# A mixture-of-experts block in which the second expert call's norm, queries and first head are issued during the end of the first call, with a bound on gathers under way

### What does this kernel compute?

```python
def peer_ffn(x, w_q, sub_keys, u_emb, v_emb):            # per chunk xc of 128 tokens
    q = (xc @ w_q).reshape(128, 8, 2, 128)               # 8 heads, two halves
    s = jnp.einsum('thid,hikd->thik', q, sub_keys)       # 128 keys per half
    s1, i1 = lax.top_k(s[:, :, 0], 16)
    s2, i2 = lax.top_k(s[:, :, 1], 16)
    cand = s1[..., :, None] + s2[..., None, :]           # 256 candidates a head
    cidx = i1[..., :, None] * 128 + i2[..., None, :]
    top_s, pos = lax.top_k(cand, 16)
    eidx = take_along_axis(cidx, pos)
    u = u_emb[eidx]                                      # 16 rows of 16384 x 1024, per head and token
    hid = gelu(einsum('td,thkd->thk', xc, u))
    return einsum('thk,thkd->td', softmax(top_s) * hid, v_emb[eidx])

# the end of first_block's loop over layers
h = h + mod[:, 2] * mix
xn2 = modulate(rms_norm(h, norm2_g[l]), mod[:, 3], mod[:, 4])
h = h + mod[:, 5] * peer_ffn(xn2, ...)
if not last:                                             # hc was hc + mod_c[2] * mix_c
    cn2 = modulate(rms_norm(hc, norm2_g[l]), mod_c[3], mod_c[4])
    hc = hc + mod_c[5] * peer_ffn(cn2, ...)
```

### What was edited?

After the change the context mixer's slots end at 468. During the last v rows of the first call, VectorE takes the context norm, TensorE transposes and computes the queries of the second call between the weighted sums (the first transposes at slot 496, a query every second slot from 498, what is left after slot 511), and VectorE ranks the first head before it adds the last sum of the first call. The gathers of the second call wait, buffer by buffer, for the last sums of the first. Layer 1's first norm runs beside the first 40 slots of the second call and its projections over the other 472. In all three calls a gather is issued only when the sixth before it has landed. Code that only moves into functions, and the transposes' first bank, are cut here.

```diff
--- before.py
+++ after.py
@@ -26,7 +26,9 @@
 PEER_HEADS, TOPK = 8, 16
 STEPS = 2 * PEER_HEADS
 RING, LAG = 16, 2
+FLIGHT = 6
 RING_BESIDE = 10
+AHEAD = 40
 PART, PARTS = 32, 8
...
+    def late(self, program):
+
+        for share in program:
+            yield (AHEAD + (512 - AHEAD) * share) / 512
 
     def ahead_prep_pe(self, pe):
-        self.after(pe, "peer00")
-        self.modulated_pe(pe, "norm10", lambda i: self.merged[:, i, :], 2)
-        self.end(pe, "ahead ready")
+        src = [self.tmp[:, 2 * i:2 * i + 2, :].rearrange("p a b -> p (a b)") for i in range(2)]
+        for k in range(KC):
+            yield (21 + 2 * k) / 512
+            if not k:
+                pe.wait_ge(self.act, "peer01", "q out", 15)
+                pe.wait_ge(self.dve, "norm10", "scaled", 1)
+            if k >= 3:
+                pe.wait_ge(self.dve if k % 2 == 0 else self.act, "norm10", "emptied", k - 3)
+            for t in range(2):
+                ins = pe.e.transpose(self.ps[:, 5 + k % 3, t * P:(t + 1) * P], src[t][:, k * P:(k + 1) * P], self.ident[:, :])
+            pe.inc(ins, "norm10", "turn", k)
+
...
         self.norm_act(act, "norm10", [0, 1])
-        self.modulated(act, "norm10", 1, (0,), self.aheadT())
-        self.end(act, "ahead ready")
+        for k in range(0, KC, 2):
+            yield (22 + 2 * k) / 512
+            self.ahead_empty(self.act, k)
 
     def ahead_prep_dve(self, dve):
-        self.after(dve, "peer00")
-        self.mod_columns_dve(dve, 1)
-        self.rstd_dve(dve, "norm10", [0, 1], lambda i: self.merged[:, i, :])
-        self.modulated(dve, "norm10", 1, (0,), self.aheadT())
-        dve.wait_ge(self.taps_in, "taps", 1)
-        self.end(dve, "ahead ready")
+        s = self.small[:, 8:10]
+        yield 6 / 512
+        dve.wait_ge(self.act, "norm10", "squares")
+        dve.inc(dve.x.tensor_scalar(s, s, 1.0 / D, EPS, ALU.mult, ALU.add), "norm10", "mean")
+        yield 18 / 512
+        dve.wait_ge(self.pool, "norm10", "rstd")
+        for i in range(2):
+            dst = self.tmp[:, 2 * i:2 * i + 2, :].rearrange("p a b -> p (a b)")
+            dve.inc(dve.x.tensor_scalar(dst, self.h[:, i, :], self.small[:, 8 + i:9 + i], None, ALU.mult), "norm10", "scaled", i)
+        for k in range(1, KC, 2):
+            yield (22 + 2 * k) / 512
+            self.ahead_empty(self.dve, k)
 
     def ahead_prep_pool(self, pool):
+        yield 16 / 512
         self.norm_pool(pool, "norm10", 2)
-        self.end(pool, "ahead ready")
 
     def ahead_sp(self, sp):
         proj_w, conv_w = self.ahead_w()
...
     def ahead_pe(self, pe):
+        yield from self.ahead_prep_pe(pe)
+        yield from self.late(self.ahead_turns_pe(pe))
+
+    def ahead_turns_pe(self, pe):
...
-                pe.wait_ge(self.act, "peer01", "q out", 15)
+                pe.wait_ge(self.act, "norm10", "emptied", 6)
+                pe.wait_ge(self.dve, "norm10", "emptied", 7)
...
-                               ("mix", 27, [dve] * 4)], 16, 500)
+                               ("mix", 27, [dve] * 4)], 16, 468)
...
                 dve.wait_ge(self.pe, name, "mix", c, i)
                 self.side_empty(dve, dve.x.tensor_tensor(t, self.ps[:, self.side_bank(name, "mix", n), :], v["row"][:, cols], ALU.mult), name, "mix", n)
                 dve.inc(dve.x.tensor_tensor(hh, hh, t, ALU.add))
+        dve.mark(name, "mixed")
...
-    def peer_sp(self, sp, l, stream, row):
+    def peer_sp(self, sp, l, stream, row, behind=None):
         name = f"peer{l}{stream}"
         keys = self.peer_views()["keys"]
         for c in range(4):
             if c == 1:
                 sp.wait_ge(self.dve, f"norm2{l}{stream}", "normed")
                 self.keys_in.inc(sp.e.dma_start(keys, self.d["keysT"][l]), name, "keys")
-                self.load_row(sp, 0, row(5), name, "gate")
+        if behind:
+            sp.wait_ge(self.dve, behind, "summed", 1)
+        self.load_row(sp, 0, row(5), name, "gate")
...
+    def peer_first_pe(self, pe, l, stream, behind=None):
+
+
+        name, p = f"peer{l}{stream}", self.peer_views()
+        yield 0
+        pe.wait_ge(self.dve, f"norm2{l}{stream}", "normed")
+        self.transposed_pe(pe, f"{name} xT", lambda t: self.merged[:, t, :], 2, *((3, 5) if behind else ()))
+        pe.wait_ge(self.act, f"{name} xT", "turned", 3)
+        for i in range(16):
+            yield (1 + i) / 2
+            self.peer_query_pe(pe, name, p, i)
+            if i == 1:
+                if behind:
+                    pe.wait_ge(self.dve, behind, "diag", PARTS - 1)
+                self.peer_scores_pe(pe, name, p, 0)
+            elif i == 5:
+                self.peer_scores_pe(pe, name, p, 1)
+
+    def peer_pe(self, pe, l, stream, behind=None):
...
@@ -1844,6 +1896,8 @@
                 pe.wait_ge(self.dve, name, "diag", part)
                 if part == 4:
                     pe.wait_ge(self.dve, name, "summed", 0)
+                elif part == 0 and behind:
+                    pe.wait_ge(self.dve, behind, "summed", 1)
...
+    def summed_dve(self, dve, name, p, tile, h, t):
+
         dve.wait_ge(self.row_in[0], "row", name, "gate")
...
-
-    def peer_dve(self, dve, l, stream, ahead=False):
+        dve.mark(name, "out", tile)
+
+    def peer_first_dve(self, dve, l, stream, behind=None):
+
         name, p = f"peer{l}{stream}", self.peer_views()
-        dve.wait_ge(self.pe, f"{name} xT", "turn", 3)
-        if ahead:
+        if behind:
             dve.inc(dve.x.memset(self.bc[:, 5, BANK:BANK + SEQ + 2], 0.0))
-        for a in range(2):
-            dve.inc(dve.x.memset(p["diag"][a], 0.0))
+        else:
+            dve.wait_ge(self.pe, f"{name} xT", "turn", 3)
+            for a in range(2):
+                dve.inc(dve.x.memset(p["diag"][a], 0.0))
         alone(self.route_dve(dve, l, name, p, 0))
+
+    def peer_dve(self, dve, l, stream, then=None):
...
-                    self.summed_dve(dve, name, p, 0, self.h[:, 2 * stream, :])
-        self.summed_dve(dve, name, p, 1, self.h[:, 2 * stream + 1, :])
-
-    def peer_pool(self, pool, l, stream):
+                    self.summed_dve(dve, name, p, 0, self.h[:, 2 * stream, :], self.merged[:, 0, :])
+        if then:
+            then()
+        self.summed_dve(dve, name, p, 1, self.h[:, 2 * stream + 1, :], self.tmp[:, 2:4, :].rearrange("p a b -> p (a b)"))
...
+            elif behind and at < ring_behind:
+                last = max(n for n in range(len(order)) if n % ring_behind == at)
+                pool.wait_ge(self.pe, behind, "sum", order[last][1] // 2)
+            elif behind:
+                pool.wait_ge(self.pe, "ctx", "mix", 1, 1)
+            if at >= FLIGHT:
+                pool.wait_ge(self.gathered[(at - FLIGHT) % ring], name, *order[at - FLIGHT])
             if kind == "u":
                 if e % TOPK == 0:
                     pool.wait_ge(self.dve, name, "experts", e // TOPK)
...
-        self.ahead_prep_sp(sp)
-        self.peer_sp(sp, 0, 1, self.mod_row(0, 1))
+        sp.wait_ge(self.pe, "peer00", "scores", STEPS - 1)
+        sp.wait_ge(self.dve, "ctx", "mixed")
+        self.norm_sp(sp, "norm201", (3, 4, 5), self.d["norm2_g"][0:1, :], self.mod_row(0, 1, 3))
+        self.taps_in.inc(sp.e.dma_start(self.small[:, 288:312].rearrange("p (k t) -> p k t", t=3), self.d["conv_w"][1]), "taps", 1)
+        self.peer_sp(sp, 0, 1, self.mod_row(0, 1), "peer00")
...
-        together(self.peer_pe(pe, 0, 0), [(0, 1, self.ctx_pe(pe.beside()))])
-        self.end(pe, "peer00")
-        self.ahead_prep_pe(pe)
-        self.after(pe, "ahead ready")
-        together(self.peer_pe(pe, 0, 1), [(0, 512, self.ahead_pe(pe.beside()))])
+        alone(self.peer_first_pe(pe, 0, 0))
+        together(self.peer_pe(pe, 0, 0), [(0, 1, self.ctx_pe(pe.beside())), (496, 500, self.peer_first_pe(pe, 0, 1, "peer00"))])
+        together(self.peer_pe(pe, 0, 1, "peer00"), [(0, 512, self.ahead_pe(pe.beside()))])
...
-        self.end(act, "peer00")
-        self.ahead_prep_act(act)
-        self.after(act, "ahead ready")
+        act.wait_ge(self.dve, "ctx", "mixed")
         self.norm_act(act, "norm201", [2, 3])
-        together(self.peer_act(act, 0, 1), [(0, 512, self.ahead_act(act.beside()))])
...
-        together(self.peer_dve(dve, 0, 0), [(0, 1, self.ctx_dve(dve.beside()))])
-        self.end(dve, "peer00")
-        self.ahead_prep_dve(dve)
-        self.after(dve, "ahead ready")
-        self.norm_dve(dve, "norm201", [2, 3], xn, (3, 4, 5), True)
-        together(self.peer_dve(dve, 0, 1, True), [(0, 512, self.ahead_dve(dve.beside()))])
+
+        def then():
+            self.norm_dve(dve, "norm201", [2, 3], xn, (3, 4, 5), True)
+            self.mod_columns_dve(dve, 1)
+            dve.wait_ge(self.taps_in, "taps", 1)
+            self.peer_first_dve(dve, 0, 1, "peer00")
+
+        self.peer_first_dve(dve, 0, 0)
+        together(self.peer_dve(dve, 0, 0, then), [(0, 1, self.ctx_dve(dve.beside()))])
```

(98 more changed lines are left out.)

### Where does the old version spend its time?

How to read it: one execution, slowest core, us unless ns; L and a number is a source line. 1 busy time by engine, 2 the same in 40 slices (tenths; PEclk the granted TensorE clock), 3 DMA queues, 4 the chain that set the end, 5 groups by cost and what they waited for, 6 DMA issues and landing times.

```text
span 4237.6 us, 28473 instructions
## 1 busy us (share of the span) xinstructions
PE 3282.7 (77%) x10226; PEld 1383.9 (33%) x10226; DVE 1964.6 (46%) x4413; ACT 378.3 (9%) x923; POOL 1545.7 (36%) x1607
## 2 busy tenths in 40 slices
PE   8989879767988877678878879787456656796776
PEld 3463334422442325322222213445011111144343
DVE  0051043767766644656766422345666665212131
ACT  1000041011000001000000010131000000002121
POOL 0010000455665652566666600002566666400000
PEclk9989999887999998889989989998788887898888
DMA  4134414887999996899999964216899999832322
GB/s 181 60 119 181 157 70 167 330 309 286 409 409 401 401 369 264 337 394 401 410 410 409 395 253 156 91 60 255 304 362 361 370 363 368 323 122 80 123 81 80
DMA packets 257129, 1125.38 MB, mean 266 GB/s; under 512 B 29552, under 2 KB 34672, under 8 KB 237788
## 3 DMA queue, kind: packets, MB, share of 16 engines
q0 software_dynamic: 221184, 805.40, 49.4%
q1 hardware_dynamic: 32380, 312.82, 19.0%
q10 hardware_dynamic: 3424, 5.34, 0.3%
HBM read 1117.06 MB, written 6.40 MB: 265 GB/s over the span
## 4 chain that ended last, share of the span: by engine, by line
PE 45%; DVE 20%; DMA 14%; POOL 7%; issue 5%; another core or an unknown queue 5%; ACT 2%; SPq 1%; DVEq 0%; ACTq 0%; POOLq 0%
PE ps L228 15%; DVE big L1994 8%; DMA big<-in_u,xT 7%; POOL big L2025 7%; PE ps L1854 5%; DMA big<-in_v,xT 4%; PE ps L587 4%; PE ps L1793 4%; PE ps L342 4%; DMA w<-in_w_in 2%; PE ps L599 1%; PE ps L527 1%; PE ps L1412 1%; PE ps L1330 1%
## 5 line engine op out<-in xcount | busy, mean ns | idle before, releaser
L1854 PE MATMUL ps<-big,bc 128*32 128x512 f32 x3072 | 1056.1, 689 | 339.5 <-DMA big<-in_v,xT 254.0
L1994 DVE CUSTOM_DVE_ANT_0 big<-big,ps 128x1024 f32<-128x1024 f32 x768 | 921.7, 1214 | 270.8 <-DMA big<-in_u,xT 221.7
L2025 POOL DMA_INDIRECT big<-in_u,xT x768 | 731.1, 952 | 650.4 <-issue 200.6
L2025 POOL DMA_INDIRECT big<-in_v,xT x768 | 732.0, 953 | 383.9 <-issue 203.6
L228 PE MATMUL ps<-w,xT 128*128 128x512 f32 x1408 | 623.2, 605 | 19.6 <-DMA w<-in_w_in 13.1
L1854 PEld LDWEIGHTS ps<-big,bc 128*32 128x32 f32 x3072 | 194.2, 118 | 1076.6 <-DMA big<-in_v,xT 535.8
L228 PEld LDWEIGHTS ps<-w,xT 128*128 128x128 f32 x1408 | 272.5, 194 | 365.9 <-issue 353.5
L342 PE MATMUL ps<-w,small 128*2 128x512 f32 x384 | 183.2, 633 | 41.0 <-DMA w<-in_w_mod 40.3
L467 POOL TENSOR_TENSOR small<-small 128x32 f32<-128x32 f32 (+1 forms) x8 | 33.2, 4155 | 486.2 <-DVE small L438 334.8
L1793 PE MATMUL ps<-tmp,w 128*128 128x256 f32 x768 | 180.0, 396 | 13.5 <-issue 11.3
L587 PE MATMUL ps<-w,xT 128*128 128x512 f32 x384 | 172.9, 610 | 17.3 <-DMA w<-in_w_in 15.5
(11 more groups left out here) (296 smaller groups left out, 3114.7 us busy)
## 6 DMA issues: line engine op xcount, KB each, us to landing
w<-in_w_in SPq DMA_DIRECT2D x58, 2048.0 KB
w<-in_w_mod SPq DMA_DIRECT2D x24, 2048.0 KB
w<-in_w_conv SPq DMA_DIRECT2D x24, 1536.0 KB
w<-in_peer_wq SPq DMA_DIRECT2D x12, 2048.0 KB
w<-in_w_out SPq DMA_DIRECT2D x10, 2048.0 KB
w<-in_conv_out_w SPq DMA_DIRECT2D x6, 2048.0 KB
big<-in_u,xT POOLq DMA_INDIRECT x768
big<-in_v,xT POOLq DMA_INDIRECT x768
```

The lines of the kernel that those rows point to most:

```text
L1854: ins = pe.e.matmul(self.ps[32 * g:32 * g + 32, 2 + half, :], p["diag"][part % 2][:, 256 * g + 32 * m:256 * g + 32 * m + 32], p["ring"][:, ...
L1994: dve.inc(dve.e.tensor_tensor_reduce(out=row, in0=row, in1=p["xc"], scale=1.0, scalar=0.0, op0=ALU.mult, op1=ALU.add, accum_out=p["hid"][t ...
L2025: ins = pool.e.indirect_dma_start(p["ring"][:, slot, :], None, table, bass.IndirectOffsetOnAxis(index, 0))
```

### What were the times without the change?

| | |
|---|---|
| time, median of 3 runs | 4214.61 us (4201.41 to 4250.85) |
| the profiled execution's own time, its span | 4238.88 us, 4237.6 us |
| TensorE busy (matmul) | 3282.7 us, 77% |
| VectorE busy | 1964.6 us, 46% |
| GpSimd busy | 1545.7 us, 36% |
| gathers, share of 16 DMA engines over the span | 805.40 MB, 49.4% |
| HBM read over the span | 1117.06 MB |
| chain that ended last: TensorE, VectorE, DMA, GpSimd, issue | 45%, 20%, 14%, 7%, 5% |

### What happened to the run time?

The edit cost 0.7% of the run time.

The changed kernel takes 4252.23 us (median of 15 runs) where the kernel before takes 4223.63 in the same comparison: a ratio of 1.007, 95% interval 1.005 to 1.0091. That is 28.6 us more. The forecast was 4187 us, and 28 us less.

What follows compares the result with a forecast made beforehand. DMA engines bound the calls but not the 54 us between them; 54 less 10, 8 and 10 to 16 leaves 20 to 26, plus a few for projections: about 28 us gained, 4187 us, 8 in 10 between 4125 and 4255.

Steps and rivals of the forecast that it cites:

- the gap between the calls shrinks: Between first and second call: of 54 us with nothing gathered, most goes; some 10 us of hole remain.
- The queries among the last sums: End of first call: seven queries cost TensorE 12 us, with transposes some 16, part of it in waits for rows.
- The bytes of the query weights beside the last v rows: End of first call: query weights, keys and rows, about 6.5 MB, share the DMA; 10 to 16 us off the gain.
- The few us for projections that no longer hold up the first v sums: Second call: projections no longer delay the first v sums, adding a few us to the gain.
- The bound of six changes little: All three calls: six gathers at 6 us unloaded latency allow one each us; the third call needs one each 1.39 us.
- The forecast's own way to the slower side: All 1536 gathers: landing takes 8.8 us under load, costing 120 us, kernel 4305 us; slower by over 1%: 0.21.
- The denser context mixer I take as zero: First call: squeezing the context mixer's slots was taken to cost nothing.

### Why was the prediction wrong?

The forecast was 28 us faster; the kernel became 28.6 us slower. **The main cause is two costs that the forecast put at nothing or next to it, and a gain that was handed back.** The bound of six gathers under way costs time: without it the changed kernel's ratio to the kernel before is 1.0031 (1.0014 to 1.0048) instead of 1.007 (1.005 to 1.0091), and the bound added alone to the kernel before gives 1.0061 (1.0039 to 1.0084). The context mixer squeezed to end at slot 468 costs 0.31% by itself (1.0013 to 1.0049). And the overlap, which was to pay for it all, brings nothing net: the changed kernel without the bound and the kernel before with only the squeezed mixer have the same ratio, 1.0031. By the two intervals a net of up to some 10 us either way (an estimate) would not have shown.

- **That the gap between the calls shrinks was right, but it shrank by half only.** The time between the last gather of the first call and the first of the second fell from 54.2 to 26.7 us, where the forecast left some 10 us of hole; TensorE was busy in all of the 26.7 us. Around it, 16.3 us more went into the last 32 v rows and 15.5 us more into the first 32 u rows of the second call (changed kernel without the bound, against the kernel before with the squeezed mixer).

- **The gain at the start of the second call was lost to a wait in an in-order program, which the prediction did not look at.** It counted time up to the first dot and, but for a few us, took the rest of the call as unchanged. After the first 16 u rows the call needs the second head ranked, on VectorE between the dots. VectorE has layer 1's norm in its program there, and its mean waits for a Square that ScalarE takes only after copying all 16 queries: 11.7 us in the changed kernel, 19.1 us without the bound. With that norm 16 slots later, and still without the bound, the first 32 gathers took 59.5 us instead of 75.5, and the launch 4234.26 us, a ratio of 0.9969 (0.9952 to 0.9986). This is the one run that was faster than before.

- **The queries among the last sums were sized at half.** The prediction read eight queries in 13.8 us off 64 matmul records, but a query is 16 records; it costs 3.65 us, and seven cost 25.6 us, not 12. That alone did not set the end: with all but two queries moved behind the last sum (without the bound) the gap shrank by a further 19 us, to 7.5, but the first 32 u rows grew by 18, because the chain through all queries, their copies and the Square had not moved, and the launch kept its ratio of 1.0031.

- **The bytes of the query weights beside the last v rows were counted about right, their time rather too high.** The forecast had 6.5 MB and 10 to 16 us. By rates and times of the traces some 7 MB more moved in slots 480 to 511 than with the squeezed mixer alone (an estimate). Eight slots in the middle of these rows (488 to 496) took 20.4 us with the overlap, at 410 GB/s, and 13.0 without, at 335: 7 us. Another 7 us went into slots 504 to 511 (18.8 against 11.7), where GpSimd waited for sums that stood behind the transposes and the first queries. That these two account for most of the 16 us is read from the traces; no run took the loads away.

- **The few us for projections that no longer hold up the first v sums came, and went again.** Gathers 544 to 640 took 146.3 us in the changed kernel without the bound, against 155.9 in the kernel before with only the squeezed mixer; but gathers 640 to 1023, with the projections over 472 slots instead of 512, took 572.2 against 560.2. This too is read from single traces; no run changed the projections alone.

- **"The bound of six changes little" was wrong for two calls of three.** The argument took 6 us from issue to dot with nothing else under way, and six gathers in that time. It nearly held for the third call, where only gathers run (its first 480 slots took 723.8 us with the bound in the changed kernel, 720.0 without). With weight loads beside the gathers it failed. In the kernel before, the second call issues a gather each 1.49 us (479 in 715.6 us), so that six are issued in 9.0 us. Of the 15 gathers of this part that its chain of waits shows, 14 took 9.4 to 16.1 us to land, and those of the third call 5.5 to 6.8. So the trace of before already showed the trouble. In the changed kernel GpSimd then waited 41.2 us for landings in the second call, most of it in place of other waits, and gathers 544 to 1023 took 730.2 us, at 387 GB/s, against 718.5, at 394, without the bound. The forecast's own way to the slower side, that a gather under load lands too late for six of them, was the right mechanism. It priced this at 120 us, evenly over all three calls; measured, by the ratios, were 16 us in the changed kernel and 26 alone, and by the traces most of it in the first two.

- **"The denser context mixer I take as zero" was wrong.** With it alone gathers 0 to 480 took 829.6 us instead of 816.6, and the 32 slots that it freed gave back only 6.3 us. Why it costs is open. The first 200 gathers, where the DMA engines' share is 0.86, take 3.9 us of the 13.0, and the other 280, where it is 1.00 to 1.01 in both kernels, take 9.1: so it is not only that side work sets the pace where transfer does not.

The traces are single executions. Their stretches agree in sign with the medians, but differ from them by some us: the bound's removal is 22.6 us over gathers 0 to 1023 by the traces, and about 16 us by the ratios.

### What carries over to other kernels?

When work is pulled ahead into the end of a stage, follow the second thing that the next stage needs, not only the first: here the first gather of the second call came 27 us sooner after the last of the first, and the second head's indices then waited behind an unrelated norm on an in-order engine. A bound on transfers under way must be sized for the stretch with the most other traffic, not for the unloaded latency. The landing times that the trace of before shows there tell whether it will bite: compare them with the time in which that many are issued. And before a stage's side work is squeezed to make room at its end, measure that step alone: here it cost 13.0 us for 6.3 us of room.

### What did the hardware show that was not expected?

At one place the issue of a gather straight behind a small operation on GpSimd itself took twice its usual time. The timeline of GpSimd in the changed kernel:

```profile
1605.29 0.94 POOL L2094 DMA_INDIRECT big<-in_v,xT  x1 [0.30 <-issue]
1606.26 0.72 POOL L268 TENSOR_TENSOR small<-small 128x2 f32<-128x2 f32 x1
1607.27 1.92 POOL L2094 DMA_INDIRECT big<-in_v,xT  x1 [0.29 <-PE ps L1908]
1609.49 0.95 POOL L2094 DMA_INDIRECT big<-in_v,xT  x1 [0.30 <-issue]
```

It was 1.92 us here and 2.01 us at the same place in the three changed kernels without the bound, against 0.94 to 0.96 us for its neighbours. The operation ahead of it is not enough to explain it: in the kernel with layer 1's norm 16 slots later, the issue straight behind the same operation of that norm took 1.01 us.

```profile
1710.53 0.72 POOL L268 TENSOR_TENSOR small<-small 128x2 f32<-128x2 f32 x1
1711.45 1.01 POOL L2092 DMA_INDIRECT big<-in_v,xT  x1 [0.20 <-issue]
```

One microsecond a call costs little here, and no run looked into it.
